# RG-LRU on eight cores: the addition of the two directions' results moved from VectorE to GpSimd for seven of eight channel blocks

**Profile.** One profiled execution on the slowest core, in us unless ns is written; L12 is line 12 of the kernel. 1 busy time (PEld: TensorE's weight loads), 2 busy tenths in 40 slices (PEclk: granted clock), 3 DMA queues, 4 the chain that ended last, 5 costly groups with the idle time before them and its releaser, 6 DMA issues.

```text
span 1374.6 us, 20431 instructions; the slowest of 8 cores (1360.0 to 1374.6 us)
## 1 busy us (share of the span) xinstructions
PE 947.1 (69%) x6514; PEld 448.9 (33%) x6514; DVE 921.0 (67%) x1468; ACT 872.4 (63%) x1301; POOL 122.8 (9%) x123
## 2 busy tenths in 40 slices
PE   0358977587686758878888759976665557741795
PEld 0233433343333324444443324432222222210332
DVE  3364768888788623546463447745899989998675
ACT  4477769698796715565656534436888887794232
POOL 0100010101001050111000100001122220010000
PEclk9968999799897679999999969988878788885798
DMA  9990030303003073757120668731111110002767
GB/s 287 288 215 5 11 33 5 40 1 36 9 5 36 1 121 41 78 89 78 44 32 1 163 148 244 223 120 15 20 20 20 19 14 7 5 0 78 252 210 241
DMA packets 109881, 111.82 MB, mean 81 GB/s; under 512 B 68896, under 2 KB 87504, under 8 KB 108880
## 3 DMA queue, kind: packets, MB, share of 16 engines
q1 hardware_dynamic: 34816, 83.24, 18.8%
q0 software_dynamic: 74960, 27.27, 17.8%
HBM read 108.89 MB, written 25.19 MB: 98 GB/s over the span
## 4 chain that ended last, share of the span: by engine, by line
PE 28%; DVE 25%; issue 17%; ACT 15%; DMA 11%; POOLq 1%; DVEq 1%; SPq 1%; ACTq 1%; POOL 0%
DVE phase L1228 10%; DVE phase L1220 8%; PE psum L759 7%; PE psum L571 6%; PE psum L849 5%; DMA phase<-w_mod 4%; DVE phase L1231 3%; PE psum L629 3%; DMA y_all<-phase 3%; ACT persist L927 1%; ACT phase L1187 1%; ACT phase L1028 1%; DVE persist L1220 1%; DMA o_k<-phase 1%; ACT phase L917 1%
## 5 line engine op out<-in xcount | busy, mean ns | idle before, releaser
L571 PE MATMUL psum<-persist 128*128 128x512 bf16 x1280 | 332.9, 415 | 136.3 <-ACT phase L1172 104.1
L1220 DVE TENSOR_TENSOR phase<-psum,phase 128x512 f32<-128x512 f32 (+3 forms) x224 | 153.7, 704 | 167.9 <-ACT phase L1108 64.1
L571 PEld LDWEIGHTS psum<-persist 128*128 128x128 bf16 x1280 | 130.3, 105 | 318.0 <-issue 203.9
L759 PE MATMUL psum<-persist 128*128 128x512 bf16 x640 | 157.6, 396 | 34.2 <-POOLq L1780 11.1
L849 PE MATMUL psum<-phase,persist 128*128 128x512 bf16 x640 | 154.6, 397 | 26.5 <-DVE phase L1220 26.5
L917 ACT ACTIVATE phase<-phase 128x1024 bf16<-128x1024 f32 x60 | 63.3, 1054 | 134.0 <-DVE phase L1220 127.6
L1220 DVE TENSOR_TENSOR phase<-phase 128x1024 bf16<-128x1024 f32 (+5 forms) x76 | 109.4, 1448 | 31.6 <-ACT phase L1187 25.1
L1228 DVE SCALAR_TENSOR_TENSOR phase<-phase,psum 128x128 f32<-128x128 f32 x304 | 105.2, 346 | 37.5 <-PE psum L665 6.4
L1228 DVE SCALAR_TENSOR_TENSOR phase<-psum,persist,phase 128x256 bf16<-128x256 f32 (+2 forms) x128 | 106.7, 877 | 22.6 <-ACT phase L1145 12.7
L1228 DVE SCALAR_TENSOR_TENSOR phase<-phase 128x512 bf16<-128x512 f32 (+3 forms) x84 | 96.7, 1182 | 18.7 <-ACT phase L1164 14.4
L1093 ACT ACTIVATE phase<-phase 128x768 bf16<-128x768 f32 (+1 forms) x64 | 50.1, 789 | 79.5 <-DVE phase L1220 79.4
(11 more groups left out here) (141 smaller groups left out, 1394.5 us busy)
## 6 DMA issues: line engine op xcount, KB each, us to landing
phase<-xall SPq DMA_DIRECT2D x20, 1024.0 KB, 16.8
phase<-w_mod SPq DMA_DIRECT2D x12, 1024.0 KB, 16.8
xres<-phase SPq DMA_DIRECT2D x10, 1024.0 KB, 7.9
phase<-xres SPq DMA_DIRECT2D x10, 1024.0 KB, 6.8
y_all<-phase SPq DMA_DIRECT2D x10, 1024.0 KB, 8.3
persist<-w_in_e POOLq DMA_DIRECT2D x32, 256.0 KB, 8.9
persist<-w_mod POOLq DMA_DIRECT2D x12, 512.0 KB, 7.4
phase<-pm SPq DMA_DIRECT2D x4, 1280.0 KB, 8.7
```

The source lines that it names most:

```text
L571: ins = pe.matmul(out, lhsT=w[:, k, c0:c0 + n], rhs=rhs_of(k), start=k == 0, stop=k == 7)
L759: ins = pe.matmul(bk, lhsT=w[:, k, c0:c0 + 128], rhs=hT_all[:, k, t0:t0 + 512], start=k == 0, stop=k == 7)
L1220: return dve.tensor_tensor(out=out, in0=in0, in1=in1, op=op)
```

**Starting point.**

| what | value |
|---|---|
| median of three runs | 1375.62 us |
| the profiled execution, slowest core (core 1) | 1374.6 us |
| spans of the eight cores in it | 1360.0 to 1374.6 us |
| RG-LRU stage in its trace, about | 910 to 1270 us |
| one channel block, from the first product with the square root to the next block's (1048.68 to 1089.40 us) | 40.72 us |
| busy in 1062 to 1100 us (38 us): PE, DVE, ACT, POOL | 22.16, 34.60, 32.41, 7.44 us |
| granted TensorE clock in that stretch | 0.78 |

**Reference program.**

```python
def odd_mixer(h, w_in, w_out, conv_w, conv_b, gate_w, gate_b, lam, s0):
    xb, g = jnp.split(h @ w_in, 2, axis=-1)
    xc = centred_dwconv(xb, conv_w, conv_b).astype(jnp.float32)
...
    for d in range(2):
        gates = jnp.einsum('bthi,ghij->gbthj', xblk, gate_w[d].astype(jnp.float32)).reshape(2, B, T, W_C)
        gates = gates + gate_b[d].astype(jnp.float32)[:, None, None, :]
        r = jax.nn.sigmoid(gates[0])
        i = jax.nn.sigmoid(gates[1])
        log_a = -RG_C * r * jax.nn.softplus(-lam[d].astype(jnp.float32))
        a = jnp.exp(log_a)
        u = jnp.sqrt(-jnp.expm1(2.0 * log_a)) * (i * xc)
        if d == 1:
            a, u = jnp.flip(a, axis=1), jnp.flip(u, axis=1)
        hs, h_fin = linear_recurrence(a, u, s0[:, d].astype(jnp.float32))
        outs.append(jnp.flip(hs, axis=1) if d == 1 else hs)
        finals.append(h_fin)
    y = ((outs[0] + outs[1]) * jax.nn.silu(g.astype(jnp.float32))).astype(h.dtype)
    return y @ w_out, jnp.stack(finals, axis=1)
```

**Change tried.** VectorE's `total` keeps the copies of the final states, and does the addition only for block 7. For blocks 0 to 6 GpSimd does it, in place in the same fp32 tile, between its load of the gate weights and its next cast. `y` and the ScalarE square wait for `rg_sum` as before, which GpSimd now raises.

```diff
--- before.py
+++ after.py
@@ -1615,11 +1615,12 @@
                     last = L.u[c % 2][d][:, 2048:2560].rearrange("p (s t) -> p s t", s=2)[:, :, 255 if d == 0 else 0]
                     ins = dve.tensor_copy(out=rgfin[:, :, d, c], in_=last)
                 ins.then_inc(*sg["rg_fin"].up(c))
-                q.wait_ge(*sg["rg_fin"].at(c))
-                tt(L.u[c % 2][0], L.u[c % 2][0], L.u[c % 2][1], ALU.add).then_inc(*sg["rg_sum"].up(c))
+                if c == 7:
+                    q.wait_ge(*sg["rg_fin"].at(c))
+                    tt(L.u[1][0], L.u[1][0], L.u[1][1], ALU.add).then_inc(*sg["rg_sum_last"].up(c))
 
             def y(c):
-                q.wait_ge(*sg["rg_sum"].at(c))
+                q.wait_ge(*sg["rg_sum_last" if c == 7 else "rg_sum"].at(c))
                 q.wait_ge(*sg["rg_taken"].at((c, 0, 2, None)))
                 tt(yT_all[:, c, :], L.u[c % 2][0], L.gs, ALU.mult).then_inc(*sg["rg_y"].up(c))
 
@@ -1759,6 +1760,11 @@
                         q.wait_ge(*sg["rg_gtmm"].at((c - 1, 1, 4, 1)))
                     pool.tensor_copy(out=L.xcb[:, cols], in_=L.xc[c % 2][:, cols]).then_inc(*sg["rg_xcb"].up((c, s_)))
 
+            def total(c):
+                q.wait_ge(*sg["rg_scan"].at((c, 1)))
+                q.wait_ge(*sg["rg_fin"].at(c))
+                pool.tensor_tensor(out=L.u[c % 2][0], in0=L.u[c % 2][0], in1=L.u[c % 2][1], op=ALU.add).then_inc(*sg["rg_sum"].up(c))
+
             gates(0)
             gates(1)
             cast(0)
@@ -1769,6 +1775,8 @@
                     load_w(worder["rg", c + 2])
                 if c >= 1 and c + 1 < 8:
                     gates(c + 1)
+                if c >= 1:
+                    total(c - 1)
                 if c + 1 < 8:
                     cast(c + 1)
 
```

**Effect.** New time over old: 1.006, so slower.

The changed kernel took 1386.11 us (median of 20 runs) beside 1377.46 us for the kernel before (20 runs). The ratio is 1.006, with a 95% interval of 1.0046 to 1.0074: slower by 0.6%, about 8.3 us. An execution now and then is some per cent slower, with a lower granted TensorE clock on one die or both; the medians include such runs and the ratios leave them out.

The account below looks back on a forecast made before the run. The prediction took ScalarE's own work and its hand-offs with TensorE to bound each block, not VectorE. Removing 19.8 us from VectorE would gain little: 1375.6 - 0.5 = 1375.1, predicted as 1375 us, range 1371 to 1381.

Parts of the forecast that it names:

- VectorE does not set the length of a block: In a 40.7 us channel block, VectorE idles 2.72 us for ScalarE; ScalarE's work and TensorE hand-offs close the loop.
- only 0.5 us of the 2.83 would come through: At VectorE's second product, the last tanh ends at 1071.14 against a start at about 1071.6, so it moves only 0.5 us.
- GpSimd's addition would take an estimated 11 us: GpSimd's addition of 2560 columns, estimated from a cast's 4.35 us for 2048 columns, would end between 1071 and 1077.
- the sum would be ready in time: First consumers, ScalarE's second square and VectorE's product with the gate, come at about 1083.4 and 1083.9: slack 17 us.
- up to 1 us was forecast: In the last block, without the next block's taps, slack is some 10 us, so up to 1 us may be lost once.
- the addition on GpSimd puts nothing on the path that sets the end: GpSimd's addition from about 1066.0 has slack above its estimated length, and the sum includes no cost for it.
- mutual blocking: VectorE and GpSimd hold each other up: 2.5 us in each of seven blocks, about 1393 us; slower by over 1%: 0.09.
- the time would stay within 1%: Whole kernel: chance 0.88 for a time within 1%, 0.03 for faster and 0.09 for slower by over 1%.

**Why the prediction was wrong.**

**The main cause.** The kernel became slower by 0.6% (ratio 1.0046 to 1.0074) because GpSimd's addition and VectorE's two products `v`, which read two inputs from SBUF (the on-chip memory that the engines share), shut each other out. VectorE issued the first product 0.15 us before GpSimd's addition, which waited for its end; the second product then waited for the addition, and took 8.22 us instead of 2.82. So 5.4 us of waiting came to VectorE in five of the seven blocks (2.9 and 4.2 us in the first two, where it first waited for ScalarE) for the 2.83 us of work that left. With the addition moved behind the products, beside the convolution taps that read one input from PSUM (the memory that TensorE writes into), the second product took 2.83 us again, and the kernel took 1.0018 (1.0001 to 1.0034) of the time before. With only 8 of the 2560 columns added, it took 1.0011 (0.9995 to 1.0028). With one more addition on GpSimd in the kernel before, and VectorE's own kept, it took 1.0143 (1.0119 to 1.0167). That the two SBUF inputs make the difference is read from the products against the taps; the taps are also shorter instructions (0.7 to 2.4 us each), and no run changed the inputs of one and the same instruction.

The Trainium skill, page "SBUF — State Buffer", section "Who interferes with whom", states this rule: a VectorE instruction with two SBUF inputs contends with a GpSimd instruction that reads SBUF, and the second to issue is blocked until the first is done, while one with at most one SBUF input, outside the two-port modes, does not contend. The traces agree, with 8.22 us against 2.82 for the product, and 9.62 us for the six taps beside GpSimd's addition as without it.

**The account of a block.** VectorE's own work was 40.72 - 2.72 = 38.0 us before. It loses 2.83, gains 5.4 in the product `v` and 1.68 (4.51 - 2.83) in the product with the square root, which makes 42.25 us; 42.17 were measured, with no wait for ScalarE. Of the 7.1 us of new cost the removed work covered 2.83 and the slack 2.72; the net that was measured in such a block is 42.17 - 40.72 = 1.45 us. The first and the last of the seven intervals grew less or not at all (40.5 to 40.8 us after 40.2 to 40.9, and 33.5 after 33.2 to 34.1), and the whole stage grew by 7.5 us.

**The 1.68 us are a consequence of the first loss.** GpSimd's cast of 2048 columns is issued 0.22 us after VectorE's product with the gate, waits for it, and ends 4.35 us after its start. Before, VectorE stood waiting for the square root in that time, and its next product began after the cast's end (1048.68 against 1047.94; before, core 1):

```profile
1043.59 4.35 POOL L1760 CAST phase<-phase 128x2048 bf16<-128x2048 f32 x1 [6.49 <-DVE phase L1228]
...
1048.68 2.83 DVE L1220 TENSOR_TENSOR phase<-phase 128x2560 f32<-128x2560 f32 x1 [2.49 <-ACT phase L1187]
```

Once VectorE was late, that product began at once, at 1054.15, against a cast that ended at 1055.99, and ended 2.67 us after it. With the addition cut to 8 columns, and with it moved beside the taps, VectorE was on time again and the product took 2.83 us. No run changed the cast alone, so this step is read from the traces.

**Step by step.**

- That VectorE does not set the length of a block and had 2.72 us to spare: right. With 8 columns on GpSimd the stage took 351.5 us against 351.4 before, though 19.8 us of work were gone from VectorE. That ScalarE and its hand-offs with TensorE set it instead fits this, but no run shortened them.
- That only 0.5 us of the 2.83 would come through, behind the wait for the last tanh, and would only lengthen the wait for the square root: right. In the run with 8 columns VectorE waited 2.63 us for the last tanh, and 3.06 us for the square root instead of 2.72.
- That GpSimd's addition would take an estimated 11 us, from a cast's 4.35 us for 2048 columns: wrong by a factor of two. Beside the taps it took 5.64 us for 2560 columns. The 4.35 us were no price of a cast; more than half were waiting for VectorE. (GpSimd's spans in a profile are rough; the account of the loss itself goes by VectorE's durations.) In block 0, where the product with the gate does not run beside it, the same cast took 1.89 us (by line, core 0, 900 to 960 us, ns):

```profile
L1761 POOL CAST phase<-phase x2: 609/1250/1892, 923.6 to 936.8; 128x512 bf16<-128x512 f32 x1, 128x2048 bf16<-128x2048 f32 x1
```

- That the sum would be ready in time, with 17 us between the addition's start and ScalarE's second square: right that it was in time, but the room was about 15 us, from 1073.32 to 1088.0; the addition ended at 1081.46. Only in the last block did that square wait, for 0.2 us, where up to 1 us was forecast.
- That the addition on GpSimd puts nothing on the path that sets the end, so that VectorE's remaining instructions keep their durations: this is the step that failed. The term was put at nothing without a reason. The forecast named mutual blocking only as its strongest way to the slower side, with about 1393 us, and left it out of the likeliest case. The mechanism was that one. It stopped VectorE for 5.4 + 1.7 us a block instead of 8, and the net was 1.45 us in a full block instead of 2.5; so the time was 1386 us, above the range that ended at 1381. Of the 11.0 us between 1375.1 and 1386.1, the change made 8.7 and the forecast gain that did not come 0.5; the other 1.8 are the starting value, a median of three runs, 1375.62 us, where twenty gave 1377.46.
- That the time would stay within 1%: it did, but by luck. The forecast had no cost to cover, and there was one of 7.1 us a block, of which the freed work and the slack happened to cover 5.5.

The trace of before held the warning: the cast of 512 columns beside the taps took 0.61 us, which is 2.4 us for 2048 columns, and the one of 2048 columns beside the product with the gate took 4.35 (before, core 1):

```profile
1076.98 0.61 POOL L1760 CAST phase<-phase 128x512 bf16<-128x512 f32 x1 [26.56 <-DVE phase L1228]
...
1084.08 4.35 POOL L1760 CAST phase<-phase 128x2048 bf16<-128x2048 f32 x1 [6.49 <-DVE phase L1228]
```

The Trainium skill, page "GPSIMD Engine Reference", section "3.1 Elementwise — side-by-side cycle accounting", gives 4497 ns for an fp32 addition of 2048 columns on GpSimd; that would be an estimated 5.6 us for 2560. The trace agrees, with 5.64 us beside the taps.

**What to carry to other kernels.**

Before work goes from VectorE to GpSimd, list what VectorE executes while the moved instruction will run, and how many of those take two inputs from SBUF: here the one that was issued second waited for the other's end, and its wait stood inside its own duration and not in the idle column. Put the moved instruction beside VectorE work that reads PSUM, as the run with the addition beside the taps did; to put it where VectorE waits for something else was not tried. And ask first whether VectorE is what a block waits for: here, freeing it of 19.8 us was worth nothing even without the collision.

**What the runs showed of the hardware.**

- A GpSimd addition of 2560 fp32 columns took 5.64 us where nothing blocked it, and 8.14 us where it first waited for a product of 2.83 us. VectorE needs 2.83 us for the same addition.
- An addition of 8 columns had a span of 2.75 us on GpSimd, which ended within 0.1 us of the end of the VectorE product issued 0.14 us before it.
- VectorE's product with the gate kept its 2.8 us beside the cast issued 0.22 us later, and the cast paid 2.5 us; the product with the square root issued during the cast paid 1.68 us. In each of these pairs the one issued second paid.
- Six taps of 9.6 us in total, each with one input from PSUM and one from SBUF, kept their time beside a GpSimd addition that read two tiles of SBUF.
